# A gated-delta layer: its decode-state update over 128 rows instead of 32, two small copies issued ahead of an addition, and the output norm of the last prompt tile after the eight heads

**Profile.** The page is one execution under the profiler, slowest core; times in us unless marked ns, Lnnn a source line. Parts: engine busy times, 40 slices in busy tenths (PEclk is TensorE's granted clock), DMA queues, the critical chain, the costliest instruction groups (busy, mean ns, idle before and its releaser), DMA issues.

```text
span 2994.0 us, 55238 instructions
## 1 busy us (share of the span) xinstructions
PE 2856.4 (95%) x24167; PEld 2748.7 (92%) x24167; DVE 1375.4 (46%) x1847; ACT 969.2 (32%) x1687; POOL 614.0 (21%) x515
## 2 busy tenths in 40 slices
PE   7999899999999899979999999999999998999998
PEld 6997699999999888859999998999999985999998
DVE  4554543344677343254344354334365544434432
ACT  5555331222333323222222223222235555222222
POOL 0002241122310021104122144112230011412213
PEclk9999999999999898769999999999999999999999
DMA  3336433433322100223443331433342255243432
GB/s 116 86 88 206 121 104 122 133 119 126 99 77 78 36 2 2 58 78 94 146 134 122 121 122 61 133 124 122 122 122 83 82 159 167 89 134 117 128 122 99
DMA packets 441991, 318.38 MB, mean 106 GB/s; under 512 B 18109, under 2 KB 428398, under 8 KB 439415
## 3 DMA queue, kind: packets, MB, share of 16 engines
q1 hardware_dynamic: 432023, 277.10, 30.8%
q0 software_dynamic: 9728, 37.75, 4.1%
HBM read 299.52 MB, written 71.68 MB: 124 GB/s over the span
## 4 chain that ended last, share of the span: by engine, by line
PE 86%; DVE 5%; ACT 4%; issue 2%; DMA 1%; POOL 1%; SPq 1%; ACTq 0%; DVEq 0%; POOLq 0%
PE acc L233 70%; PE misc L963 1%; PE misc L1810 1%; PE misc L1821 1%; ACT a_sw L1174 1%; PE misc L909 1%; PE acc L1939 1%; PE misc L975 1%; PE misc L1825 1%; PE acc L1880 1%; PE acc L1020 1%; ACT a_p L1130 1%; PE misc L1964 1%; PE misc L1878 1%; DVE a_t L1300 1%
## 5 line engine op out<-in xcount | busy, mean ns | idle before, releaser
L233 PE MATMUL acc<-act_hi,w_hi 128*128 128x272 f32 x3856 | 816.4, 293 | 23.3 <-DVE act_lo L283 13.8
L233 PE MATMUL acc<-act_lo,w_hi 128*128 128x272 f32 x3856 | 800.9, 289 | 0.0
L233 PE MATMUL acc<-act_hi,w_lo 128*128 128x272 f32 x3856 | 800.7, 289 | 0.0
L218 DVE TENSOR_TENSOR w_lo<-w_raw,w_hi 128x1024 fp32r<-128x1024 f32 (+1 forms) x367 | 586.1, 1597 | 308.8 <-ACT w_hi L211 307.2
L233 PEld LDWEIGHTS acc<-act_hi,w_hi 128*128 128x128 f32 x3856 | 606.1, 189 | 32.5 <-issue 19.3
L211 ACT ACTIVATE w_hi<-w_raw 128x1024 fp32r<-128x1024 f32 (+1 forms) x367 | 387.9, 1057 | 693.6 <-PE acc L233 640.4
L233 PEld LDWEIGHTS acc<-act_lo,w_hi 128*128 128x128 f32 x3856 | 608.3, 189 | 0.0
L233 PEld LDWEIGHTS acc<-act_hi,w_lo 128*128 128x128 f32 x3856 | 607.8, 189 | 0.0
L233 PE MATMUL acc<-h_hi,w_hi 128*128 128x272 f32 x2048 | 425.8, 289 | 0.0
L233 PE MATMUL acc<-h_lo,w_hi 128*128 128x272 f32 x2048 | 422.4, 287 | 0.0
L233 PE MATMUL acc<-h_hi,w_lo 128*128 128x272 f32 x2048 | 421.9, 287 | 0.0
(11 more groups left out here) (378 smaller groups left out, 2497.6 us busy)
## 6 DMA issues: line engine op xcount, KB each, us to landing
w_raw<-mlp_w SPq DMA_DIRECT2D x256, 512.0 KB, 3.9
new_a_kv_s<-cache_a_kv SPq DMA_DIRECT2D x128, 381.0 KB, 4.5
s_kv<-cache_a_kv POOLq DMA_DIRECT2D x40, 768.0 KB, 10.3
w_raw<-a_w_in SPq DMA_DIRECT2D x54, 512.0 KB, 4.2
w_raw<-b_w_in SPq DMA_DIRECT2D x32, 512.0 KB, 4.1
w_raw<-a_w_out SPq DMA_DIRECT2D x16, 576.0 KB, 4.1
s_kv<-cache_a_kv POOLq DMA_DIRECT2D x32, 192.0 KB, 9.4
new_a_kv_s<-cache_a_kv SPq DMA_DIRECT2D x16, 372.0 KB, 4.6
```

What stands on the lines that cost most here:

```text
L218: nc.vector.tensor_tensor(w_lo[:, t.slot, 0:t.kt, :], w_raw[:, t.raw, 0:t.kt, :], w_hi[:, t.slot, 0:t.kt, :].bitcast(F32), ALU.subtract).t ...
L233: last = nc.tensor.matmul(acc[:, t.first % 2, s, 0:HALF], w[:, t.slot, k, :], a[:, k, s * HALF:(s + 1) * HALF], start=(k == 0 and i == 0), ...
```

**Old kernel.**

| what | value |
|---|---|
| median of 3 runs | 2994.1 us (2992.93 to 3008.1) |
| profiled execution, its own time | 2995.78 us |
| its span in the trace | 2994.0 us |
| mean granted TensorE clock over the span | 0.966 |
| TensorE matmuls busy | 2856.4 us (95%) |
| VectorE / ScalarE / GpSimd busy | 1375.4 (46%) / 969.2 (32%) / 614.0 (21%) us |
| TensorE's share of the chain that ended last | 86% |

**Reference program.**

```python
def step(S, xs):
    qe_i, u_i, w_i, attn_i, kd_i, dl_i = xs
    v_new = u_i - jnp.einsum('bhcd,bhde->bhce', w_i, S)
    o_i = jnp.einsum('bhcd,bhde->bhce', qe_i, S) + jnp.einsum('bhcs,bhse->bhce', attn_i, v_new)
    S = S * dl_i[..., None, None] + jnp.einsum('bhcd,bhce->bhde', kd_i, v_new)
    return S, o_i
...
o = rmsnorm(o, norm_w) * jax.nn.silu(z)          # per head, over its 128 values
y = o.reshape(B, T, H_B * DV_B).astype(h.dtype) @ w_out
```

**Modification.**

`b_vmask` becomes 128 rows instead of 32: GpSimd sets rows 32 to 127 to zero once, in two memsets ahead of the heads, and VectorE goes on writing rows 0 to 31. The state matmuls contract over all 128 rows (rows 32 to 127 of `b_kd` hold an earlier prompt tile's keys, which meet the zeros). `own(0)` and `own(1)` are issued ahead of `add_squares(QT - 1)`. The rest of the last prompt tile's norm (sums, root, scaling) moves behind the eight heads, beside the sample tile's, with both logarithms ahead of both exponentials.

```diff
@@ -1529,7 +1529,7 @@
         Q_EPS = P * 1e-3
         b_abf = sq[0:2 * HB_, :]
         b_wn, b_V = w_raw[:, 0, 0:HB_, :], w_raw[:, 1, 0:HB_, :]
-        b_vmask = b_M[0:NS, :, :, :].rearrange("p a h n -> p (a h n)")
+        b_vmask = b_M[:, :, :, :].rearrange("p a h n -> p (a h n)")
         b_late = b_gt[0:NS, :, :].rearrange("p h n -> p (h n)")
         b_ub = b_late[:, 0:4 * NS].rearrange("p (q n) -> p q n", q=2)
         b_ot = b_late[:, 4 * NS:4 * NS + 2 * P].rearrange("p (q n) -> p q n", q=2)
@@ -1673,6 +1673,11 @@
                         gated(i - 1)
                 pool.wait_ge(b_m, LEVELS * QT + 2)
                 nc.gpsimd.memset(b_own[:, :, :], 0.0).then_inc(b_zero, 1)
+                pool.wait_ge(b_tu, LEVELS * QT + 2)
+                pool.wait_ge(b_zero, 5)
+                nc.gpsimd.memset(b_vmask[NS:2 * NS, :], 0.0).then_inc(b_zero, 1)
+                nc.gpsimd.memset(b_vmask[2 * NS:P, :], 0.0).then_inc(b_zero, 1)
+                pool.wait_ge(b_zero, 7)
                 pool.wait_ge(b_wT, QT + 1)
                 nc.gpsimd.memset(b_ub[:, :, :], 0.0).then_inc(b_zero, 1)
 
@@ -1944,7 +1949,6 @@
                 pe.wait_ge(b_oc, 2 * QT)
                 pe.wait_ge(b_s, 16)
                 old_state(0)
-                out_sums(QT - 1, [misc[2], misc[3]])
                 for h in range(HB_):
                     if h + 1 < HB_:
                         old_state(h + 1)
@@ -1956,14 +1960,14 @@
                     nc.tensor.matmul(acc[:, h % 2, 1, 0:NS], b_V[0:NS, h, :], b_e2[0:NS, QT % 2, h, 0:NS],
                                      start=False, stop=True).then_inc(b_ob, 1)
                     pe.wait_ge(b_vm, h + 1)
-                    if h == 1:
-                        pe.wait_ge(b_rt, 2 * QT - 1)
                     if h >= 2:
                         pe.wait_ge(b_sd, h - 1)
                     for s in range(2):
-                        last = nc.tensor.matmul(misc[2 * (h % 2) + s][:, :], b_kd[0:NS, QT % 2, h, :], b_vmask[:, s * 512:(s + 1) * 512],
+                        last = nc.tensor.matmul(misc[2 * (h % 2) + s][:, :], b_kd[:, QT % 2, h, :], b_vmask[:, s * 512:(s + 1) * 512],
                                                 start=True, stop=True)
                     last.then_inc(b_su, 1)
+                pe.wait_ge(b_sd, HB_ - 1)
+                out_sums(QT - 1, misc[0:2])
                 out_sums(QT, [acc[:, 0, hb, :] for hb in range(2)])
                 pe.wait_ge(b_sd, HB_)
                 for o in range(KD):
@@ -2182,10 +2186,18 @@
                         v_new_copy(h + 1)
                     act.wait_ge(b_ob, 16 + h + 1)
                     nc.scalar.activation(b_qkv[:, h, SEQ:TOK], acc[:, h % 2, 1, 0:NS], ACT.Copy).then_inc(b_oc, 1)
-                    if h == 0:
-                        out_root(QT - 1, [misc[2], misc[3]])
                 out_squares(QT)
-                out_root(QT, [acc[:, 0, hb, :] for hb in range(2)])
+                for j, bank in ((QT - 1, misc[0:2]), (QT, [acc[:, 0, hb, :] for hb in range(2)])):
+                    act.wait_ge(b_os, j + 1)
+                    act.wait_ge(b_on, QT - 1)
+                    for hb in range(2):
+                        last = nc.scalar.activation(b_rs[j][:, 4 * hb:4 * hb + 4, 0:width(j)],
+                                                    bank[hb][:, 0:4 * width(j)].rearrange("p (h n) -> p h n", h=4),
+                                                    ACT.Ln, scale=1.0 / P, bias=eps_o[:, 0:1])
+                    last.then_inc(b_rt, 1)
+                act.wait_ge(b_rt, 2 * QT)
+                for j in (QT - 1, QT):
+                    nc.scalar.activation(b_rs[j][:, :, 0:width(j)], b_rs[j][:, :, 0:width(j)], ACT.Exp, scale=-0.5).then_inc(b_rt, 1)
                 act.wait_ge(b_su, HB_)
                 act.wait_ge(b_on, QT + 1)
                 for h in range(HB_):
@@ -2400,7 +2412,7 @@
                 def normed(j):
                     w, tc = width(j), tcols(j)
                     rs = b_rs[j][:, :, 0:w]
-                    dve.wait_ge(b_rt, 2 * j + 2)
+                    dve.wait_ge(b_rt, 2 * j + 3 if j == QT - 1 else 2 * j + 2)
                     dve.wait_ge(b_zo, j + 1)
                     nc.vector.scalar_tensor_tensor(b_z[:, :, tc], b_z[:, :, tc], nw, rs, ALU.mult, ALU.mult).then_inc(b_on, 1)
 
@@ -2436,8 +2448,7 @@
                     decayed_q(i + 1)
                     left_keys(i + 1)
                 new_state(QT - 1, 1)
-                add_squares(QT - 1)
-                dve.wait_ge(b_zero, 6)
+                dve.wait_ge(b_zero, 8)
                 dve.wait_ge(b_wc, QT + 1)
                 dve.wait_ge(b_u, 2 * (QT + 1))
 
@@ -2457,21 +2468,23 @@
 
                 own(0)
                 own(1)
+                add_squares(QT - 1)
                 for h in range(HB_):
                     dve.wait_ge(b_vTc, h + 1)
                     if h >= 1:
                         dve.wait_ge(b_su, h)
-                    nc.vector.tensor_tensor(b_vmask[:, :].rearrange("p (b e) -> p b e", b=DEC_B),
+                    nc.vector.tensor_tensor(b_vmask[0:NS, :].rearrange("p (b e) -> p b e", b=DEC_B),
                                             b_V[0:NS, h, :].unsqueeze(1).to_broadcast([NS, DEC_B, P]),
                                             b_bmask[:, :].unsqueeze(2).to_broadcast([NS, DEC_B, P]), ALU.mult).then_inc(b_vm, 1)
                     if h >= 1:
                         state_out(h - 1)
                     if h + 2 < HB_:
                         own(h + 2)
-                    if h in (1, 3):
-                        normed(QT - 2 + h // 2)
+                    if h == 1:
+                        normed(QT - 2)
                 state_out(HB_ - 1)
                 add_squares(QT)
+                normed(QT - 1)
                 normed(QT)
                 for h in range(HB_):
                     dve.wait_ge(b_ohi, h + 1)
```

**Estimate beforehand.** TensorE was taken to set the head loop's time except at the start, head 1's hole and the tail. Terms -2.7 - 1.5 - 4.8 - 3.0 + 2.5 = -9.5 us, passed on whole, gave 2984.5 us, range 2976 to 2991.

**Effect.** Change in run time: -0.6%.

| | median us | runs (lowest to highest) | ratio to before, 95% interval |
|---|---|---|---|
| before | 2993.38 | 20 (2984.19 to 3009.19) | |
| changed | 2972.31 | 20 (2966.23 to 3001.62) | 0.994 (0.9923 to 0.9956) |

The account below looks back on a forecast made before the run.

Parts of the forecast that it names:

- start: copies ahead of the addition: Before head 0: with the weight copies ahead of VectorE's addition of squares, the 4.66 us wait ends some 2.7 us earlier.
- sums out of the loop: Between heads 0 and 1: the last prompt tile's 3.15 us sums leave; counted as 1.5 us, next matmuls meeting the low clock.
- hole: head 1's state matmul waits for the norm's logarithm: In head 1: the state matmul's 4.82 us idle wait for the logarithm to read its banks goes, saving 4.8 us.
- clock in the loop: Between 1300 and 1330 us: 128 rows may raise TensorE's clock from 0.77; 3 of a possible 7 us counted.
- tail behind the heads: After head 7: larger exponential and scaling before the projection, with a delayed logarithm, give back about 2.5 us.
- The feared outcome: All heads: clock stays at its lower level, adding some 17 us to the loop, about 3002 us; slower had chance 0.03.

**Why the prediction had the direction and most of the places right, and the size wrong.**

The main cause of the gain is TensorE's clock in the loop over the heads, which matmuls over all 128 rows keep up: 9.6 us of the 17.6 that the stage lost, some 6.8 of them from the rows alone. The second is a removed wait of 4.8 us. With the state matmuls put back to 32 rows alone, the loop took 49.5 us instead of 40.4 at a mean granted clock of 0.74 instead of 0.96; with 128 rows alone added to the kernel before it took 49.8 instead of 58.2. (The loop runs from the first old-state matmul to the end of the last state matmul.) For the whole stage, from the end of the last prompt matmul to the first projection matmul, the four combinations were:

| stage, us | 32 rows | 128 rows |
|---|---|---|
| norm and copies as before | 71.2 | 62.3 |
| norm behind the heads, copies first | 64.2 | 53.6 |

So the rows are worth 8.9 to 10.6 us and the moved norm with the copies 7.0 to 8.7, and together 17.6; each is worth 1.7 more beside the other than alone. That is one execution of each combination; the ratios of the whole time agree with them (0.994 for both, 0.9971 for the norm and copies, 0.998 for the rows) but for the two single parts have intervals of about 0.3% to either side.

Step by step:

| step | forecast, us | traces, us |
|---|---|---|
| start: copies ahead of the addition | -2.7 | -1.1 (wait 4.66 to 3.52) |
| sums out of the loop | -1.5 | -3.2 |
| hole: head 1's state matmul waits for the norm's logarithm | -4.8 | -4.8 |
| clock in the loop | -3.0 | -9.6 (the rest of the loop's 17.8) |
| wait of head 7's state matmul | nothing | -0.2 (1.01 to 0.82) |
| tail behind the heads | +2.5 | +1.3 (8.4 to 9.7) |
| sum | -9.5 | -17.6 |

- The step that failed is the size of the clock term. The forecast named the mechanism, read from a loop that was busy 29.66 of 30 us at a clock of 0.77: partly filled rows hold the clock down. It then worked out that the full clock was worth 7 us in those 30, and counted only 3 of them; the traces showed 9.6. About 6.8 of these are the rows': with the 128 rows alone added to the kernel before, the loop behind head 1's state matmul took 27.9 us instead of 34.9, of which 0.2 is a shorter wait. Another 2.7 came with the hole, which the forecast counted for its idle time alone: with 128 rows and the hole kept, head 1's state matmul behind it still took 3.75 us, and the next old-state matmuls 0.9 us too long; without the hole the state matmul takes 1.98. So an effect that the runs show whole was priced at less than half, and what the wait did to the clock behind it was put at nothing. Counted from the 2994.1 us that the forecast started from, the stage's 17.6 us give 2976.5 us, at the lower end of the forecast range (2976 to 2991). The measured 2972.3 us lies below it, as the two medians are 21.1 us apart. No trace places the 3.5 us beyond the stage; the interval of the gain (13 to 23 us) allows for them.
- That the rows, and not only the gaps, hold the clock down was read from little: beside the loop, the forecast had a stretch at 0.61 that it called 64-row matmuls, and that held 32-row and 128-row ones as well. It is now shown three ways: with 32 rows and no idle at all in heads 1 to 6, the clock was 0.76; with 128 rows and the 4.8 us hole still there, it fell once behind the hole and was 1.00 from head 2 on; and with 128 rows in only one half of the heads, that half ran at 1.00 and the other at 0.60 to 0.73, in either order. The Trainium skill (TensorE: Matmul & The Clock Gate, section What's actually happening) says that the clock gate is set by how busy TensorE has been recently, and that it has the two states 1.2 and 2.4 GHz. The levels agree with the trace (the same state matmuls took 3.75 or 1.96 us); "busy" cannot be read as "a matmul is running", since 35.67 of 35.67 busy us went with 0.76.
- The start was mis-sized the other way. The forecast counted 2.7 us for issuing the copies of the old-state weights ahead of an addition on VectorE, and called that addition the last part of TensorE's wait; the six copies, 0.6 us, still stood behind it. The addition took 2.39 us because GpSimd's gating product ran at the same time; by itself it takes 1.21. Put first, the first copy took over the wait (2.02 us instead of 0.17). With the product held back until head 0's values were there, the copy took 0.17 and the start 1.67 us. Even then the stage gained only 0.5 us, because the matmuls that began earlier ran at the lower level.
- The sums of the last prompt tile, taken out of the loop, were halved to 1.5 us in the forecast, since the next matmuls were to meet the low clock in their place. In the traced execution they did not: head 1's old-state matmuls took 1.96 us, as before, and all 3.15 us were gained. With the gating product held back they did meet it (2.77 us), so this gain hangs on when the clock comes back. That it offsets the miss at the start (1.7 us against 1.6) is luck.
- The idle time of the hole was right: 4.82 us, and no wait in head 1 after.
- The tail, the norm's steps moved behind the eight heads, was counted somewhat too dear (2.5 us against 1.3): the sums took 1.98 us at full clock beside the last state addition, and the small exponential ran beside the larger scaling.
- The feared outcome, a clock at the lower level through all heads, did not come; without the added rows the moved norm and the copies still gained 7.0 us of the stage.

**What to carry to other kernels.**

Where TensorE is busy all the time and its granted clock is still below 1, look at how many rows its matmuls contract over; zeros in the idle rows can be a cheap cure, since here two memsets of 0.95 us, off the path, and 0.1 us a head (4.72 against 4.61 at the same clock) bought 9 to 11 us of the stage. Price such an effect from the busy time of the stretch times the missing clock (29.66 us times 0.23 is 6.8 here, and the rows alone gave about as much), and give the on and the off case each a chance, not the mean of both. Count a wait with what TensorE loses behind it: the 4.8 us hole cost 2.7 us more at the lower clock. An operation that seems long may be blocked by another engine: compare it with its fellows of the same size before counting its length as a gain.

**What the runs showed of the hardware.**

- With 32-row state matmuls between old-state matmuls, TensorE never idle, the granted clock alternated between its two levels (mean 0.73 and 0.76 over such stretches of two kernels); with 128 rows, of which 96 are zeros in the moving operand, it stayed at 1.00 once it was there, unless a wait of 4.8 us came between. How few rows would do was not tried.
- GpSimd's elementwise product (128 by 1024, two inputs) held a small VectorE copy until it ended, 2.02 us instead of 0.17, and the hold moved with the product. The Trainium skill (SBUF — State Buffer, section Who interferes with whom) describes a port pair that VectorE and GpSimd share as an exclusive lock for a whole instruction; the trace agrees, as the copy ended with the product at 1290.2. In one trace GpSimd's product was the slower one: started 0.05 us behind a VectorE product of 1.21 us, it took 3.38 us instead of 2.35.
- The unchanged prompt tiles ran at a clock of 0.76 to 0.98 between 1125 and 1200 us in different executions, and much of the scatter of the whole time arises ahead of the heads: the first old-state matmul started at 1290.64 us in the profiled execution of the changed kernel and at 1264.81 us with the gating product held back, an execution that was 31 us shorter.
